# Squares of the differential heads on ScalarE, a row-wise write of the dilated product, and value products issued ahead of projection items

**Trace summary.** How to read it: one execution, slowest core, us unless ns; L and a number is a source line. 1 busy time by engine, 2 the same in 40 slices (tenths; PEclk the granted TensorE clock), 3 DMA queues, 4 the chain that set the end, 5 groups by cost and what they waited for, 6 DMA issues and landing times.

```text
span 3055.2 us, 53459 instructions; the slowest of 8 cores (3043.4 to 3055.2 us)
## 1 busy us (share of the span) xinstructions
PE 2818.4 (92%) x17908; PEld 1396.0 (46%) x18192; DVE 1477.9 (48%) x2225; ACT 1169.6 (38%) x1868; POOL 511.5 (17%) x576
## 2 busy tenths in 40 slices
PE   5999999888888899999999999988888889999998
PEld 2444444444445444444444444444444554444444
DVE  3354326687555633413354523267775556234225
ACT  4211016566666630110371110267666675101114
POOL 0010010454333000001000100025443320010010
PEclk9999999999999999999999999999999999999999
DMA  6242030110003121323365422101000031131132
GB/s 163 42 70 35 8 56 11 22 15 16 13 14 64 22 49 18 52 42 49 69 180 151 70 42 40 27 11 16 15 15 12 12 63 22 28 55 32 18 56 111
DMA packets 62611, 138.05 MB, mean 45 GB/s; under 512 B 7952, under 2 KB 8080, under 8 KB 62352
## 3 DMA queue, kind: packets, MB, share of 16 engines
q0 software_dynamic: 47232, 86.00, 17.6%
q1 hardware_dynamic: 15120, 48.60, 4.7%
HBM read 203.79 MB, written 16.78 MB: 72 GB/s over the span
## 4 chain that ended last, share of the span: by engine, by line
PE 76%; DVE 9%; issue 7%; ACT 5%; DMA 2%; POOL 1%; DVEq 0%; ACTq 0%; another core or an unknown queue 0%; SPq 0%; POOLq 0%
PE pall L642 19%; PE pall L650 19%; PE pall L665 17%; PE pall L718 6%; PE pall L881 3%; PE pall L832 3%; ACT U L1100 3%; PE pall L723 2%; DVE U L1324 2%; PE pall L760 2%; DVE U L1345 1%; PE pall L847 1%; PE pall L624 1%; PE pall L775 1%; DVE x_sb L1209 1%
## 5 line engine op out<-in xcount | busy, mean ns | idle before, releaser
L1054 ACT ACTIVATE U<-pall 128x512 f32<-128x512 f32 x352 | 210.2, 597 | 1374.8 <-PE pall L642 1369.1
L1218 DVE TENSOR_TENSOR U<-U,pall 128x512 bf16<-128x512 f32 x352 | 242.1, 688 | 902.6 <-PE pall L650 883.2
L642 PE MATMUL pall<-hT,U 128*128 128x512 bf16 x2762 | 664.5, 381 | 11.4 <-DVE hT L1197 5.9
L650 PE MATMUL pall<-hT,U 128*128 128x512 bf16 x2756 | 663.8, 381 | 7.3 <-DVE U L1218 2.8
L665 PE MATMUL pall<-U 128*128 128x512 bf16 x2753 | 611.8, 379 | 3.5 <-DVE x_sb L1209 0.2
L1100 ACT ACTIVATE U<-pall 128x1024 bf16<-128x1024 f32 (+1 forms) x472 | 430.8, 935 | 158.0 <-PE pall L760 114.1
L1209 DVE SCALAR_TENSOR_TENSOR x_sb<-pall,x_sb 128x512 f32<-128x512 f32 x512 | 351.7, 691 | 205.9 <-PE pall L665 187.7
L650 PEld LDWEIGHTS pall<-hT,U 128*128 128x128 bf16 x2816 | 276.3, 98 | 340.5 <-issue 11.5
L642 PEld LDWEIGHTS pall<-hT,U 128*128 128x128 bf16 x2816 | 275.5, 98 | 341.5 <-issue 15.9
L665 PEld LDWEIGHTS pall<-U 128*128 128x128 bf16 x2816 | 273.9, 98 | 323.4 <-issue 0.9
L718 PE MATMUL pall<-hT,U 128*128 128x512 bf16 x1207 | 302.6, 389 | 33.0 <-DVE U L1324 20.3
(11 more groups left out here) (96 smaller groups left out, 2068.0 us busy)
## 6 DMA issues: line engine op xcount, KB each, us to landing
U<-ffn_gate POOLq DMA_DIRECT2D x88, 256.0 KB, 6.4
U<-ffn_up POOLq DMA_DIRECT2D x88, 256.0 KB, 7.1
U<-ffn_down POOLq DMA_DIRECT2D x88, 256.0 KB, 7.3
x_sb<-x SPq DMA_DIRECT2D x32, 512.0 KB, 15.9
y<-U SPq DMA_DIRECT2D x32, 512.0 KB, 3.5
U<-w_in POOLq DMA_DIRECT2D x48, 256.0 KB, 3.7
U<-x SPq DMA_DIRECT2D x16, 512.0 KB, 4.7
U<-w_out POOLq DMA_DIRECT2D x16, 256.0 KB, 8.9
```

What stands on the lines that cost most here:

```text
L642: ins = e.matmul(pb[k], lhsT=wg_r[:, c % NWG, dc, :], rhs=hT[:, dc, ts], start=dc == 0, stop=dc == 7)
L650: ins = e.matmul(pb[2 + k], lhsT=wu_r[:, c % NWG, dc, :], rhs=hT[:, dc, ts], start=dc == 0, stop=dc == 7)
L1054: e.activation(out=sg[:, k, :], in_=pb[k], func=AF.Silu).then_inc(act_silu, 1)
L1218: e.tensor_tensor(out=aT[:, c % 8, tq * 512:(tq + 1) * 512], in0=sg[:, k, :], in1=pb[2 + k], op=ALU.mult).then_inc(dve_aT, 1)
```

**Starting point.**

| | before |
|---|---|
| time, median of 3 | 3055.13 us |
| the profiled execution: its time, its span | 3056.77 us, 3055.2 us |
| TensorE matmul busy | 2818.4 us (92%) |
| VectorE busy | 1477.9 us (48%) |
| ScalarE busy | 1169.6 us (38%) |
| TensorE busy, 640 to 680 us (dilated heads, first sequence) | 32.64 of 40 us |
| TensorE busy, 880 to 920 us (differential heads, first sequence) | 32.22 of 40 us |
| TensorE busy, 1120 to 1160 us (feed-forward) | 39.79 of 40 us |

**Task.**

```python
x = x + 0.5 * swiglu(rmsnorm(x, ffn1_norm), ffn1_gate, ffn1_up, ffn1_down)
h = rmsnorm(x, mix_norm); proj = h @ w_in          # diff q,k,v | dil q,k,v

# differential heads (4 of them, q and k of 2 x 64, v of 128)
p = softmax(mask(q @ k.T * scale))                 # two maps per head
attn = p[:, :, 0] - lam * p[:, :, 1]
a_out = rmsnorm(attn @ v, subln_gain) * (1.0 - lambda_init)   # mean of squares over 128

# dilated heads (8 of them, 64 wide): three branches, merged by softmax denominators
wts = softmax(stack(lses), axis=0)
b_out = sum(wts[..., None] * stack(outs), axis=0)

x = x + concat([a_out, b_out]) @ w_out
x = x + 0.5 * swiglu(rmsnorm(x, ffn2_norm), ffn2_gate, ffn2_up, ffn2_down)
return rmsnorm(x, final_norm)
```

**Change tried.** Four things are done. The multiplication that ends a dilated tile walks its output in row order and its inputs with a stride, where before it walked the inputs in a row and wrote every 16th element. The squares and sums of a differential tile leave VectorE (one multiplication and one reduction on 128 x 512) and become four ScalarE activations `Square` on 128 x 128 with `accum_out`, each followed by a wait for itself, in front of the root. The slots of the tile chain are renumbered accordingly (`NORM_AT` has one step less, the root now comes 3 to 6 slots after the tile's end, where it came 4 to 7). The flag `after_turn` becomes `values_first` and is also set for the slot that follows a rotation of units 5 to 7: there TensorE issues the value products ahead of the item.

```diff
--- before.py
+++ after.py
@@ -103,7 +103,7 @@
 
         self.part = None
         self.begin = None
-        self.after_turn = False
+        self.values_first = False
         self.ev = self.ln = self.mul = self.dpart = self.dnorm = self.dln = self.dhb = self.tt = None
 
 
@@ -132,7 +132,7 @@
 DIFF_FILL = ((2,), (6,), (9, 10), (14,), (16, 17), (19, 20), (23, 24), (26,), (28, 29), (31, 32), (34, 35), (37, 38))
 
 
-NORM_AT = {0: (3, 4, 5, 7, 8, 17), 1: (3, 4, 6, 7, 11, 17), 2: (3, 4, 5, 6, 7, 11), 3: (1, 2, 3, 4, 5, 7)}
+NORM_AT = {0: (3, 4, 5, 7, 17), 1: (3, 4, 6, 11, 17), 2: (3, 4, 6, 7, 11), 3: (1, 2, 3, 6, 7)}
 LAG = 2
 
 BATCHES, TILES, GROUP_BATCH = [], [], {}
@@ -223,13 +223,17 @@
                 mine[g].ev, mine[g + 1].ln, mine[g + 2].mul = tile, tile, tile
             else:
                 at = NORM_AT[tile.t]
-                mine[g].dpart, mine[g + at[3]].dln, mine[g + at[4]].dhb = tile, tile, tile
-                for stage in (1, 2, 3):
+                mine[g].dpart, mine[g + at[2]].dln, mine[g + at[3]].dhb = tile, tile, tile
+                for stage in (1, 2):
                     mine[g + at[stage - 1]].dnorm = (tile, stage)
-                j = g + at[5]
+                j = g + at[4]
                 mine[j].tt = tile
 
-                mine[j + 1].after_turn = True
+                mine[j + 1].values_first = True
+        for a, s in zip(mine, mine[1:]):
+            if a.rot is not None and a.rot.u > 4:
+
+                s.values_first = True
         slots.append(mine)
     return slots
 
@@ -301,6 +305,7 @@
     nr = sb("nr", [128, 4], F32)
     sz = sb("sz", [128, 2, 4], F32)
     o_b = sb("o_b", [128, 4, 128], F32)
+    sq_b = sb("sq_b", [128, 128], BF16)
     hbt = sb("hbt", [128, 4, 128], BF16)
     U16 = sb("U16", [128, 51264], BF16)
 
@@ -371,6 +376,7 @@
     act_lam, act_sin, act_pj, act_e = sem("act_lam"), sem("act_sin"), sem("act_pj"), sem("act_e")
     act_x, act_ln, act_nr, act_dl, act_ds = sem("act_x"), sem("act_ln"), sem("act_nr"), sem("act_dl"), sem("act_ds")
     act_vc = sem("act_vc")
+    act_dsq = sem("act_dsq")
     act_fsq, act_flg, act_frt = sem("act_fsq"), sem("act_flg"), sem("act_frt")
 
     dve_init, dve_hb, dve_hT, dve_aT, dve_y = sem("dve_init"), sem("dve_hb"), sem("dve_hT"), sem("dve_aT"), sem("dve_y")
@@ -914,7 +920,7 @@
                 c6["vg"] = s.vg + 1
             if s.tt is not None and s.tt.u == 7 and s.tt.t == 3:
                 pe_out_begin(e, seq)
-            if s.after_turn:
+            if s.values_first:
                 for b in s.avs:
                     pe_values(e, b)
             if s.begin is not None:
@@ -929,7 +935,7 @@
                 pe_rotate(e, s.rot, c6, c7)
                 if rot_bank(s.rot) == 6:
                     c6["rot"] = s.rot.r + 1
-            if not s.after_turn:
+            if not s.values_first:
                 for b in s.avs:
                     pe_values(e, b)
             if s.rot is not None and s.rot.u > 4:
@@ -1130,7 +1136,12 @@
 
     def act_tile_root(e, tile):
         k = tile.k
-        e.wait_ge(dve_ssd, k + 1)
+        e.wait_ge(dve_d, 4 * k + 4)
+        if k > 0:
+            e.wait_ge(act_dsq, 4 * k)
+        for j in range(4):
+            e.activation(out=sq_b[:], in_=o_t[k % 2][:, j, :], func=AF.Square, accum_out=sz[:, k % 2, j:j + 1]).then_inc(act_dsq, 1)
+            e.wait_ge(act_dsq, 4 * k + j + 1)
         e.activation(out=sz[:, k % 2, :], in_=sz[:, k % 2, :], func=AF.Ln, bias=epsc[:], scale=1.0 / 128).then_inc(act_dl, 1)
         e.wait_ge(act_dl, k + 1)
         e.activation(out=sz[:, k % 2, :], in_=sz[:, k % 2, :], func=AF.Exp, scale=-0.5).then_inc(act_ds, 1)
@@ -1366,19 +1377,19 @@
 
     def dve_tile_mul(e, tile):
         e.wait_ge(act_nr, tile.k + 1)
-        e.tensor_tensor(out=mixB[:, tile.u, tile.t * 512:(tile.t + 1) * 512].rearrange("p (i r) -> p r i", r=16),
-                        in0=xy[:, 0, :].rearrange("p (r i) -> p r i", r=16),
-                        in1=xy[:, 1, :].rearrange("p (r i) -> p r i", r=16), op=ALU.mult).then_inc(dve_mul, 1)
+        e.tensor_tensor(out=mixB[:, tile.u, tile.t * 512:(tile.t + 1) * 512].rearrange("p (i r) -> p i r", r=16),
+                        in0=xy[:, 0, :].rearrange("p (r i) -> p i r", r=16),
+                        in1=xy[:, 1, :].rearrange("p (r i) -> p i r", r=16), op=ALU.mult).then_inc(dve_mul, 1)
 
     def dve_tile_out(e, b):
 
         tile = b.tile
         k = tile.k
-        d = 5 * k
+        d = 4 * k
         o = o_t[k % 2]
         e.wait_ge(pe_av, b.n + 1)
         if k > 0:
-            e.wait_ge(dve_ssd, k)
+            e.wait_ge(dve_d, d)
         if k % 16 == 0:
             e.wait_ge(dve_mul, 16 * (b.seq + 1))
         if k >= 2:
@@ -1401,17 +1412,12 @@
             e.wait_ge(dve_od, k + 1)
             e.wait_ge(dve_d, d + 2)
             e.tensor_tensor(out=t2d, in0=t2d, in1=nr[:].unsqueeze(2).to_broadcast([128, 4, 128]), op=ALU.mult).then_inc(dve_d, 1)
-        elif stage == 2:
+        else:
             e.wait_ge(dve_d, d + 3)
             for j in range(4):
                 ins = e.scalar_tensor_tensor(out=o[:, j, :], in0=o[:, j, :], scalar=rr[:, 0, j:j + 1], in1=t2d[:, j, :],
                                              op0=ALU.mult, op1=ALU.add)
             ins.then_inc(dve_d, 1)
-        else:
-            e.wait_ge(dve_d, d + 4)
-            e.tensor_tensor(out=t2d, in0=o, in1=o, op=ALU.mult).then_inc(dve_d, 1)
-            e.wait_ge(dve_d, d + 5)
-            e.tensor_reduce(out=sz[:, k % 2, :], in_=t2d, axis=AX.X, op=ALU.add).then_inc(dve_ssd, 1)
 
     def dve_tile_scale(e, tile):
         k = tile.k
```

**After the run.** Run time went up by 0.9%.

The changed kernel takes 3083.13 us (median of four runs) against 3054.99 us: 1.009 times as long, 95% interval 1.007 to 1.011. In one of the four runs of each kernel the cores of one die had a lower granted clock (changed kernel 3254.3 us, kernel before 3409.61 us); such runs are left out of every ratio, range and difference in this document, which leaves 3080.84 to 3084.84 us against 3052.31 to 3055.13 us. The profiled execution took 3080.84 us with a span of 3078.0 us. The forecast of 3042 us had the wrong sign.

The account below looks back on a forecast made before the run. TensorE was taken to set the pace in attention; per sequence -3 (write), -6.5 (order), -2 (VectorE relief) and +5 (squares) gave -6.5 us, for two -13 us from 3055 us: 3042 us, 8 times in 10 between 3020 and 3064 us.

Parts of the forecast that it names:

- What bounds the kernel where the change acts: Attention: TensorE sets the pace, its waits about 30 us per dilated and 45 us per differential half, 150 us in both sequences.
- the price of the squares on ScalarE: Differential tiles: four squares make a block of about 2 us, charged 0.3 us for each of 16 tiles, 5 us per sequence.
- the way to the other side: Differential half: exponentials behind each 2 us block arrive late, TensorE loses 1.2 us a tile, 38 us, ending near 3070 us.
- The row-wise write: Dilated half: product falls from 2342 to about 700 ns, freeing VectorE some 50 us, little on the path; 3 us per sequence gained.
- Value products ahead of items: Differential half: 12 waits of items for the sine, 12.5 us, each covered by about 0.55 us; 6.5 us per sequence gained.
- Less work on VectorE: Differential half: squares and sums leaving VectorE shorten a few queues, among them evacuations TensorE awaited 8.3 us; 2 us per sequence gained.
- The rival that the new order itself delays exponentials: Raised for the follow-ups: value products ahead delay items, exponentials and rotations; 3065 to 3085 us with squares back on VectorE.
- The rival that ScalarE stands waiting for VectorE because the root comes earlier: Raised for the follow-ups: ScalarE waits 24 us at the squares; old root slots return 10 us or more, 3050 to 3070 us.

**Why the prediction was wrong.**

**What bounds the kernel where the change acts: right.** TensorE sets the pace in attention, and only attention changed. In the kernel before its matmuls filled 181 of 209 us of the first dilated half (the first sequence's dilated heads, from their first value product to the first differential scores) and 212 of 256 us of the first differential half (from there to the output projection).

**The main cause, and the step that failed: the price of the squares on ScalarE.** The prediction took a block of four squares for 2 us and charged 0.3 us a tile for it, 5 us per sequence, since ScalarE has slack in slots with projection items. The block's size was right: 309 ns and 187 ns, one square every 0.49 us, four in 2.0 us. The charge was too small at least sixfold. With the squares and their slots alone added to the kernel before, the time rose to 1.0187 times (3110.3 to 3114.7 us). That is 57 us over the 32 tiles, 1.8 us a tile, almost the block's whole length, although VectorE lost 1.4 us of work a tile in the same step. What happened is the way to the other side that the prediction named with 1.2 us a tile and 3070 us, and even that was too small: the exponentials behind the block come late and TensorE waits for them. TensorE's waits on ScalarE in the first differential half were 7.0 us (scores) and 1.2 us (rotations) with the squares on VectorE, and 24.2 and 11.3 us in the changed kernel.

**How little slack there was.** With one square of the four the first differential half was 253.5 us, with all four 280.2 us: the three further squares, 1.5 us, cost 26.7 us over 16 tiles, 1.7 us a tile. With none on ScalarE the half was 251.8 us, so the first square seems to have cost 0.1 us a tile only. It was not free: it brought 10.9 us of waits on ScalarE, 0.7 us a tile, and nearly the same amount, 9.8 us, went from the waits on VectorE, which had lost its squares and sums. So already one square cost about its own length. ScalarE's 38% of busy time doesn't tell this. In this program, scores can run only two batches ahead of the exponentials, and in slots without items TensorE needs 0.39 us for scores and 0.63 us for products where the exponential takes 1.02 us, so a gap in ScalarE's stream isn't made good before the next item.

**What the clock added.** In the tile looked at, TensorE stood 2.52 us behind one block, and then ran at the lower level of the clock (0.50) for some 10 us though it was busy. Between the changed kernel with squares and sums back on VectorE and the changed kernel itself, the first differential half grew by 28.4 us: 9.8 us more busy time for the same matmuls, at a mean clock of 0.91 in place of 0.95, and the rest standing. The prediction counted waits alone. The Trainium skill, page "TensorE: Matmul & The Clock Gate", section "What's actually happening", says that the throttled state is the default and that activity releases it; the fall after the stand and the return after busy work agree with that. That the clock fell because of this stand is read from the order of events in the trace; no run separated the two.

**The row-wise write: the way was right, the size far too small.** The prediction expected the product of a dilated tile to fall from 2.34 to 0.7 us and 3 us gained per sequence, and said that TensorE's waits on VectorE are mostly the length of the awaited operation. The product fell less, to 1.15 us, and yet this write alone brought the kernel to 0.9907 times, 28 us in all and 14.8 us in the first dilated half. Two things were missing. VectorE was busy 160 of 208 us in that half and works in order, so sines, evacuations and masks stood behind the long product. The write took 16.6 us out of the products and 7.4 us out of the masks, and TensorE stood for 9 us less (28.0 to 18.7 us, on cores whose traces have all matmul records, which the slowest core's before has not). And the clock: in the kernel before it fell to 0.50 three times in this half on core 3, at 618.9, 673.5 and 728.1 us, behind stands of 2.1, 2.1 and 1.1 us that a shorter one followed. With the write it stayed at 1.00 throughout, and the matmuls took 5 us less. So about a third of the gain came through the clock.

The masks became shorter because fewer of them met GpSimd at work. A mask of 128x1024 took 0.66 to 0.9 us with GpSimd idle and up to 2.3 us beside one of its TENSOR_TENSORs; 42 of 68 met one before and 34 with the write. That GpSimd is what stretches them is read from this overlap; no run moved its work.

On the strides, the Trainium skill, page "SBUF — State Buffer", section "Door 1: The DMA port swizzle", says that SBUF is served in lines of 16 bytes and that each access in a new line pays. The scattered bf16 write at 32 byte steps took 2.34 us, the row write with float32 reads at 128 byte steps 1.15 us, and the additions of the same tile that read along rows 0.68 us (they read one input from PSUM and write float32, so they are near, not equal). This agrees, and here the scattered write was the dearer side.

**Value products ahead of items: right in sign, too large.** 6.5 us per sequence were forecast, from 12 items whose wait for the sine would be covered by 0.55 us each. Alone it gave a ratio of 0.9988 (0.9977 to 1.0), 0 to 3.5 us a sequence. The cover came nearly as forecast: the waits for the sine fell from 12.5 to 7.3 us in the first differential half, and the longest stayed at 1.8 us, longer than the products that fill it. But the time came back only in part, since on a core with all records TensorE's standing in the half fell by 3.5 us, from 43.5 to 40.0 us. Where the rest went stays open.

**Less work on VectorE: right in kind, and larger than said.** 2 us per sequence were forecast. With one square of the four left on ScalarE and none on VectorE, the waits of value products on VectorE were 3.0 us in the first differential half (0.4 us for evacuations, 2.6 us for masks), against 12.8 us with squares and sums on VectorE (7.4 and 5.4 us). In the changed kernel TensorE's longer waits on ScalarE more than took their place.

**The sum, and luck in it.** The parts alone give -28 us (write), -4 us (order) and +57 us (squares, with VectorE's relief), 25 us together, and 28 us were measured. The forecast for the same three was -6, -13 and +6 us. So the squares were 51 us and the order 9 us worse than forecast, and the write 22 us better. That the miss was 41 us and not over 60 is luck: two errors of opposite sign. Without the squares on ScalarE the changed kernel takes 3019.6 to 3020.0 us, 63 us less. The rival that the new order itself delays exponentials fell: with the squares alone, in the old order, the same waits on ScalarE appear (23.7 and 10.0 us). The rival that ScalarE stands waiting for VectorE because the root comes earlier holds for a few microseconds only: with squares and root in the slots where the root stood before, the two runs took 3075.68 and 3079.08 us.

**What to carry to other kernels.**

Before work is moved to an engine with a low busy share, look at the queue in which it will stand. If that engine delivers something to TensorE at the rate at which it is used, a block of other work in its queue can cost about its whole length, whatever the average says; here four squares of 2.0 us cost 1.8 us a tile, and one of 0.5 us came out even only because VectorE was relieved by as much. No run spread the four over several slots, so whether that would help isn't shown. And a cheaper access pattern on an engine that works in order can be worth most of the time it saves, even where no wait names the operation itself: ask what stands behind it, and whether the waits that it ends also held the clock down.

**What the runs showed of the hardware.**

- A 128x128 `Square` with accumulation took 309 ns and 187 ns more for the accumulator, 0.49 us from one to the next. The Trainium skill, page "ScalarE: Activation LUTs", section "What ACT_TABLE_LOAD costs", gives 186 ns plus 0.833 ns an element for an activation with immediate scale and bias; by that an estimate is 293 ns for the first part, close to the measured one, of which 107 ns are for the elements.
- The same 512-element product took 2.34 us with a scattered bf16 write and 1.15 us with scattered float32 reads.
- Beside a GpSimd TENSOR_TENSOR a 128x1024 bf16 mask on VectorE took up to 2.3 us; with GpSimd idle it took 0.66 to 0.9 us.
- After a stand of 2.52 us the granted clock of TensorE was 0.50 for about 10 us, although it was busy for most of them. In the kernel before it also fell, on core 3 at 728.1 us, behind two stands of 1.1 us close together.
